# Entries of the dense and expert feed-forward: x turned from h in SBUF, branches ahead of the wait for the item table, router weights stationary

## The diff under test

The dense item 0 is turned by PE from XH, so the first gather goes; the counts of the gather's semaphore move with it. PE and ACT take their branch without the wait for `dest_ready`; in the expert branch they turn and copy the first item's x and wait after it. ACT waits for the last output projection instead, and both ACT and DVE split only the first half of the first w1/w3 chunk ahead of x, and the second half behind it. The logits are computed with the router's weights as the stationary operand (8 columns) and h turned as the moving one, giving 8 x 512; DVE copies them to SBUF (`logit_rows`) and PE turns them back to 128 x 8 per tile. `sel` and `sel_v` move to another place in SBUF.

```diff
-SLOTS_0, X_0, Y_0 = (DENSE_ITEMS + 1) * 16, (DENSE_ITEMS + 1) * 32, DENSE_ITEMS * 32 + 16
+SLOTS_0, X_0, Y_0 = (DENSE_ITEMS + 1) * 16, DENSE_ITEMS * 32, DENSE_ITEMS * 32 + 16
...
-    sel, s1 = place("sel", [P, NSEG, NSEG], at=o5)
-    sel_v = place("sel_v", [P, NSEG, NSEG], at=s1)[0]
...
+    sel, s1 = place("sel", [P, NSEG, NSEG], at=m6)
+    sel_v, s2 = place("sel_v", [P, NSEG, NSEG], at=s1)
+    logit_rows = place("logit_rows", [NE, SEQ], at=m7)[0]
...
# POOL, dense branch
                   fetch_slots(0)
                   pool.wait_ge(stored, 2 * NT * 16)
-                  gather()
                   with pool.Fori(0, DENSE_ITEMS) as i:
...
# PE
-                        last = mm(bank[2][:, t * NE:(t + 1) * NE], hT_f[:, k, tile[t]], router_sb[:, k, :],
+                        last = mm(bank[2][0:NE, tile[t]], router_sb[:, k, :], hT_f[:, k, tile[t]],
                                   start=k == 0, stop=k == KT - 1)
...
                 last.then_inc(logits_done, 1)
+                pe.wait_ge(logits_out, 1)
+                for t in range(NT):
+                    last = tr(bank[1][:, t * NE:(t + 1) * NE], logit_rows[:, tile[t]], ident[0:NE, 0:NE])
+                last.then_inc(logits_turned, 1)
                 pe.wait_ge(routed, 1)
...
             if do_ffn:
-              pe.wait_ge(dest_ready, 1)
               with pe.If(layer < 1):
...
                       if kk == 0:
-                          pe.wait_ge(x_gathered, 32 if i is None else (i + 1) * 32)
+                          if i is None:
+                              pe.wait_ge(h_ready, NT + NB)
+                          else:
+                              pe.wait_ge(x_gathered, i * 32)
...
-                              last = tr(b_[:, at:at + P], xblk[:, b, (2 * kk + k) * P:(2 * kk + k + 1) * P], ident[:])
+                              src = XH if i is None else xblk
+                              last = tr(b_[:, at:at + P], src[:, b, (2 * kk + k) * P:(2 * kk + k + 1) * P], ident[:])
...
                   for kk in range(KT // 2):
                       e_turn_x(0, kk)
+                  pe.wait_ge(dest_ready, 1)
...
# ACT
             if do_ffn:
-              act.wait_ge(dest_ready, 1)
               with act.If(layer < 1):
...
-                  split(0, 0, 0, (0, 1))
+                  act.wait_ge(unit_done, len(units) + NW_OUT * NT)
+                  split(0, 0, 0, (0,))
                   for kk in range(KT // 2):
                       heads_x(None, kk)
-                  split(0, 0, 0, (2,))
+                  split(0, 0, 0, (1, 2))
...
                   for kk in range(KT // 2):
                       e_heads_x(0, kk)
+                  act.wait_ge(dest_ready, 1)
                   act.wait_ge(stored, 2 * NT * 16)
...
# DVE
                 dve.wait_ge(logits_done, 1)
-                rlink(copy(lg[:].rearrange("p t e -> p (t e)"), bank[2][:, 0:NT * NE]))
+                copy(logit_rows[:], bank[2][0:NE, :]).then_inc(logits_out, 1)
+                dve.wait_ge(logits_turned, 1)
+                rlink(copy(lg[:].rearrange("p t e -> p (t e)"), bank[1][:, 0:NT * NE]))
...
-                  split(0, 0, (0, 1))
+                  split(0, 0, (0,))
                   for kk in range(KT // 2):
                       remainders_x(None, kk)
-                  split(0, 0, (2,))
+                  split(0, 0, (1, 2))
```

More of the change, by code:

```diff
@@ L322, in build_program @@
     assert m15 <= nc.sbuf_usable_end, (m15, nc.sbuf_usable_end)
+    sel, s1 = place("sel", [P, NSEG, NSEG], at=m6)
+    sel_v, s2 = place("sel_v", [P, NSEG, NSEG], at=s1)
+    logit_rows = place("logit_rows", [NE, SEQ], at=m7)[0]
+    assert s2 <= m7
     first_hot = place("first_hot", [P, NT, ITEM], at=m8)[0]
@@ L387, in build_program @@
     e_loaded2 = [sem(f"e_loaded2_{r}") for r in range(2)]
+    logits_out, logits_turned = sem("logits_out"), sem("logits_turned")
     blocks_zero, slot_iota_ready = sem("blocks_zero"), sem("slot_iota_ready")
```

## The computation

```python
for layer in range(DEPTH):                       # DEPTH = 2
    ...
    x = x + concat([o_nsa, o_ssd, o_fox]) @ w_out[layer]
    h = rms_norm(x, ffn_norm[layer])
    if layer % 2 == 0:                           # dense: w1, w3 1024 x 2816, w2 2816 x 1024
        x = x + (silu(h @ w1) * (h @ w3)) @ w2
    else:                                        # experts
        logits = h @ w_router                    # 512 x 8
        top_v, top_i = top_k(logits, 2)
        gates = softmax(top_v)
        # each token's row of h goes through its two experts, weighted by its gates
        x = x + moe_ffn(h, ...)
```

## Where the time went without the edit

| what | value |
|---|---|
| median of three runs | 2298.19 us |
| the profiled execution's own time | 2299.12 us |
| its span in the profile | 2297.5 us |
| PE busy, of the span | 2089.9 us, 91% |
| DVE busy | 1332.7 us, 58% |
| ACT busy | 1098.5 us, 48% |
| first dense matmul | 387.86 us |
| first expert matmul | 1206.45 us |
| PE busy from 363 to 388 us | 4.08 us, granted clock 0.56 |
| PE busy from 420 to 700 us | 279.02 of 280 us, granted clock 1.00 |
| PE busy from 1166 to 1194 us | 6.98 of 28 us, granted clock 0.50 |
| from 1207 to 1260 us | PE busy 53.00 of 53 us, DMA share 0.97 |

### One profiled run, no edit

One profiled execution on the slowest core, in us unless ns is written; L12 is line 12 of the kernel. 1 busy time (PEld: TensorE's weight loads), 2 busy tenths in 40 slices (PEclk: granted clock), 3 DMA queues, 4 the chain that ended last, 5 costly groups with the idle time before them and its releaser, 6 DMA issues.

```text
span 2297.5 us, 30731 instructions
## 1 busy us (share of the span) xinstructions
PE 2089.9 (91%) x10850; PEld 1749.7 (76%) x10851; DVE 1332.7 (58%) x1461; ACT 1098.5 (48%) x1244; POOL 225.7 (10%) x214
## 2 busy tenths in 40 slices
PE   6988986999999499888959999999999999999996
PEld 5975885888888389667948878878878878788785
DVE  4545553544544353465448765698866577655654
ACT  3442423433434333534227654577755476545543
POOL 2122001000100102310131000001010010000000
PEclk9997997999999689889959999999999999999998
DMA  8120027665663550200429975599975589854852
GB/s 187 60 65 1 1 74 275 210 204 171 200 202 129 101 139 29 65 1 1 175 91 357 323 274 188 172 390 338 387 280 204 197 303 328 301 183 161 289 183 66
DMA packets 237496, 419.51 MB, mean 183 GB/s; under 512 B 30996, under 2 KB 117088, under 8 KB 237408
## 3 DMA queue, kind: packets, MB, share of 16 engines
q1 hardware_dynamic: 231264, 405.73, 52.1%
q0 software_dynamic: 6144, 12.64, 2.4%
HBM read 407.48 MB, written 16.87 MB: 185 GB/s over the span
## 4 chain that ended last, share of the span: by engine, by line
PE 77%; DVE 9%; issue 5%; DMA 4%; ACT 4%; POOL 0%; DVEq 0%; ACTq 0%; SPq 0%; POOLq 0%
PE bank L900 19%; PE bank L901 18%; PE bank L902 18%; PE bank L1319 3%; PE bank L1320 3%; DMA b_e_w<-in_moe_w_dram 3%; DVE b_e_w_lo L2348 2%; PE bank L1086 2%; PE bank L1343 2%; PE bank L1344 2%; PE bank L1077 1%; PE bank L1009 1%; PE bank L1050 1%; ACT b_e_w_hi L1729 1%; PE bank L1068 1%
## 5 line engine op out<-in xcount | busy, mean ns | idle before, releaser
L2348 DVE TENSOR_TENSOR b_e_w_lo<-b_e_w,b_e_w_hi 128x2048 fp32r<-128x2048 f32 (+1 forms) x194 | 405.8, 2109 | 81.8 <-ACT b_e_w_hi L1729 81.3
L1729 ACT ACTIVATE b_e_w_hi<-b_e_w 128x2048 fp32r<-128x2048 f32 (+1 forms) x192 | 339.1, 1770 | 113.4 <-PE bank L902 75.2
L900 PE MATMUL bank<-b_e_w_hi,b_e_xT 128*128 128x512 f32 (+1 forms) x768 | 293.8, 383 | 10.9 <-DVE b_e_part L2383 8.5
L902 PE MATMUL bank<-b_e_w_hi,b_e_xT 128*128 128x512 f32 (+1 forms) x768 | 289.4, 377 | 0.0
L901 PE MATMUL bank<-b_e_w_lo,b_e_xT 128*128 128x512 f32 (+1 forms) x768 | 289.0, 376 | 0.0
L2354 DVE TENSOR_TENSOR b_e_w_lo<-b_e_w,b_e_w_hi 128x2048 fp32r<-128x2048 f32 (+1 forms) x96 | 202.4, 2108 | 47.3 <-ACT b_e_w_hi L1735 47.2
L1735 ACT ACTIVATE b_e_w_hi<-b_e_w 128x2048 fp32r<-128x2048 f32 (+1 forms) x96 | 170.3, 1774 | 81.5 <-PE bank L902 63.5
L900 PE MATMUL bank<-b_w_hi,b_hT_hi 128*128 128x256 f32 (+2 forms) x576 | 180.8, 314 | 2.8 <-DVE b_hT_lo L1854 2.8
L901 PE MATMUL bank<-b_w_lo,b_hT_hi 128*128 128x256 f32 (+2 forms) x576 | 181.0, 314 | 0.0
L900 PEld LDWEIGHTS bank<-b_e_w_hi,b_e_xT 128*128 128x128 f32 x768 | 146.7, 191 | 44.5 <-DVE b_e_w_lo L2348 10.2
L902 PE MATMUL bank<-b_w_hi,b_hT_lo 128*128 128x256 f32 (+2 forms) x576 | 180.2, 313 | 0.0
(11 more groups left out here) (413 smaller groups left out, 4053.8 us busy)
## 6 DMA issues: line engine op xcount, KB each, us to landing
b_e_w<-in_moe_w_dram SPq DMA_DIRECT2D x244, 1024.0 KB, 7.4
b_f_w<-in_ffn_w_dram SPq DMA_DIRECT2D x92, 512.0 KB, 5.0
b_e_w<-in_moe_w_dram SPq DMA_DIRECT2D x48, 512.0 KB, 4.0
b_f_w<-in_ffn_w_dram SPq DMA_DIRECT2D x23, 1024.0 KB, 4.8
b_w_raw<-in_w_in_dram SPq DMA_DIRECT2D x6, 1552.0 KB, 6.6
b_wo_raw<-in_w_out_dram SPq DMA_DIRECT2D x8, 1024.0 KB, 7.3
b_w_raw<-in_w_in_dram SPq DMA_DIRECT2D x4, 1560.0 KB, 8.4
b_w_raw<-in_w_in_dram SPq DMA_DIRECT2D x4, 1536.0 KB, 14.1
```

The costliest lines, as they stand in the source:

```text
L900: mm(dst, ah, bh, start=start, stop=False)
L902: return mm(dst, al, bh, start=False, stop=stop)
L1729: fn(e_w13_hi[:, q, :, 0:w], e_w13[:, q, :, 0:w], ACT.Copy).then_inc(f_hi, 1)
L2348: tt(e_w13_lo[:, q, :, 0:w], e_w13[:, q, :, 0:w], e_w13_hi[:, q, :, 0:w].bitcast(F32), ALU.subtract).then_inc(f_lo, 1)
```

## Measured

Run time went down by 0.94%.

The changed kernel takes 2274.56 us (median of 4 runs, 2269.72 to 2278.07) against 2296.65 us before (4 runs, 2291.94 to 2304.77): a ratio of 0.9906, with a 95% interval of 0.9888 to 0.9923. That is 22 us less. The profiled spans are 2274.0 us and 2297.5 us.

A forecast was written before the change was run, and what follows sets the result against it. PE was taken to bound the feed-forward stages between their entries, but to idle at both entries, where the change acts. 2298 - 14 (dense entry) - 4 (expert entry) = 2280 us, range 2271 to 2291.

The forecast's parts named there:

- The dense term: Dense entry: store and gather leave the path, first matmul at about 373.5 us instead of 387.86, 14 us earlier.
- the expert term: Expert entry: comparison some 2 us earlier, about 3 us saved behind the table, together 5; after weight transfers 4 us net.
- The step that failed: Expert entry, behind the table: PE's 5.42 us issue and part of the turns go, remainders still follow; about 3 us saved.
- The forecast's bad case: Logits and turns at half clock (+4 us), weight transfers cancel dense gain, PE longer at half clock: 2301 us; slower 0.03.

## Afterwards

### Why the prediction was right in its outcome, and what in it was off

The forecast was 2280 us (2271 to 2291); 2274.56 us were measured, inside the range and on the forecast side. The dense term was sized right; the expert term was too small by more than half.

**The main cause.** Most of the gain, 14.7 us, comes from the dense entry. The first dense item was gathered from memory though it was still in SBUF, and the first dense matmul waited for its store (4.52 us) and its gather (8.12 us), with 2.3 us between the two. Turned from SBUF it starts 10.84 us after the last residual addition instead of 25.54 us. With the gather alone put back into the changed kernel the distance was 25.65 us again and the kernel took 2289.31 us; with the dense entry alone it took 2281.72 us; the kernel before took 2293.84 us on the chip of these two. The prediction put the first matmul at 373.5 us, which is 11.2 us after the residual addition of its trace. The four remainders, two turns and two copies that it names are 6.0 us one after another, and it added 4.3 us for them without saying what overlaps; the trace has 4.0 us (370.12 to 374.16), so the size was right and its working incomplete.

**The gain was kept.** The prediction took the dense stage as limited by PE, so that an earlier start stays. It does: from the first dense matmul to the first of the logits, with the rest of the dense stage and the next mixer between them, it is 763.3 us after and 762.3 us before. The next weights, issued 1.5 us before the first matmul, came in time.

**The logits and the clock.** The prediction expected the clock to hold longer with 128 columns moving instead of 8. It did: the granted clock was 1.00 in the stretch of the logits against 0.56, with PE busy nearly all the time in both, 10.42 of 11 us and 16.84 of 17 us. In both kernels PE was idle for 0.90 us right ahead of this stretch; before, the clock fell 2.1 us into it. With the old form alone put back into the changed kernel the last 32 matmuls took 6.64 us again instead of 3.60. From their first matmul to their last the logits, with the turns between them, took 9.3 us instead of 15.8. Practically all of the 6.4 us is the clock: at the upper level the old form's matmuls started every 0.112 us and the new form's every 0.109 us, and at the lower level, where most of the old ones ran, every 0.214 us. The Trainium skill, "TensorE: Matmul & The Clock Gate" (What's actually happening), says that the reduced clock is the default and that activity releases it. The trace agrees in that the clock rises within the dense matmuls; here it fell while PE was busy by the profile.

**What held the table.** The prediction had 3 to 5 us for the logits, less 2 for copy and turns, and so about 2 us for the start of the comparison on DVE. The terms were 6.4 and 1.2 us, and the logits were back on DVE 5.2 us sooner. Yet the table came only 3.6 us earlier: POOL subtracts two parts of the first expert weights at the same time (8.95 us), and DVE's comparisons of two SBUF operands are held until POOL's instruction ends. Before, one was held (4.43 us); now that DVE comes earlier, two are (1.86 and 4.42 us). What reached the table is that POOL started sooner, 8.3 us after the first of the logits' matmuls instead of 11.6, because ACT's copies ahead of it stand behind PE's turns of h, which were faster too. With POOL's subtractions moved behind the table on DVE, each comparison took 0.19 us and the table was another 5.9 us earlier. The Trainium skill, "Advanced Engine Details and Errata" (GPSIMD Details), says that POOL shares a read and a write interface with DVE and conflicts with instructions of DVE that have two SBUF inputs. The trace agrees: the reduction ahead of the held comparisons, with one input, ran in 0.19 us while POOL was subtracting.

**The step that failed: from the table to the first expert matmul.** The prediction granted this about 3 us, on the ground that DVE's remainders still follow the table. It was 8.5 us (12.91 to 4.37). DVE's remainders do follow the table, but they start 0.70 us behind it and three of the four are done 1.7 us later; only PE was slow to reach its expert branch, 5.42 us after the table. With PE's wait moved just inside the branch its first turn came 0.05 us after the table, and the first matmul after 7.52 us; so 5.0 us were PE's way into the branch and 3.15 us the turns done ahead of the table (together 8.16 us, from 12.53 us with both waits put back ahead of the branches to 4.37 us). The Trainium skill, "Runtime: NRT & Kernel Launch" (Instruction fetch mechanics), says that a taken branch to a target outside the pages held must fetch them by DMA before execution goes on. The trace agrees: in the three kernels with the wait ahead of the branch a packet of 16,384 bytes on an instruction queue started 1.0 us after the table and took 2.2 to 2.6 us, and PE's first turn came 1.7 to 1.9 us behind it; in the changed kernel and in the one with the wait just inside the branch no such packet fell between the table and the first expert matmul. For which engine a packet is, the trace does not record.

**Given back.** The prediction allowed 2 us for the weight transfers. Against the kernel before, the first item took 102.7 us from its first matmul instead of 100.7, which is 2.0 us, but that the two agree is in part luck: the two kernels with the waits ahead of the branches that were run as experiments took 99.2 and 99.3 us for the same stretch, and against these 3.4 to 3.5 us are given back. The transfers of the second step's weights depend on the table and moved with it, not with PE; in the chain of the changed kernel they stand right behind the table (7.87 us) and ACT waits 6.09 us for them. With the turns put back behind the table the first matmul was 3.15 us later and the item's first output only 0.5 us. The expert part as a whole gave 3.6 + 8.5 - 2.0 = 10.1 us against the kernel before, and 8.3 us up to the first output against the kernel with the dense entry alone, where 4 were predicted.

**The forecast's bad case** had half clock for longer in the dense stage and weights that come too late; no sum stood behind its 2301 us. Neither showed: the clock rose 3.2 us after the first dense matmul (at 377.3 us), sooner than before (5.5 us, at 393.3).

**What stays open.** The sizes of the expert part come from traces, one execution each; the times separate the single expert parts only at the edge of their intervals. The stages ahead of the change start up to 5.4 us apart. The three executions that came latest (366.5 to 367.3 us at the last residual addition) had a granted clock of 0.74 to 0.75 from 280 to 320 us, the five others (362.0 to 363.6 us) one of 0.86 to 0.87; why it differs in code that is the same is not shown. Nor is what fills the 1.7 to 1.9 us from the end of the instruction packet to PE's first turn.

### What to carry to other kernels

Look for a tile that is stored and gathered again while it is still in SBUF: ahead of a stage that is limited by PE its round trip can count in full, as the 14.7 us did here. Put a branch, and all work that doesn't depend on the awaited value, ahead of the wait; then measure how much of it the next thing that does depend on it (here the weight transfers) takes back. Before shortening a chain on DVE, look at what POOL does beside it, because the chain may only come to stand longer in front of POOL's instruction, and look at what starts POOL: here the table moved by what POOL's start moved.

### What the runs showed of the hardware that was not expected

- PE needed 5.1 to 5.4 us from the release of its wait to its first instruction in the expert branch (three kernels), with a packet of 16,384 bytes on an instruction queue within that time, and 0.05 us once the branch had been taken ahead. DVE, going into its own expert branch at the same point, needed 0.70 us.
- PE was busy in 16.84 of 17 us with turns and matmuls of 8 moving columns and its clock fell to the lower level; with 128 columns moving in the same work it stayed at the upper one. At the upper level both forms started every 0.11 us.
- POOL's two 4.5 us subtractions hold DVE's two-operand comparisons for the rest of the running instruction each: 0.19 us became 1.86 and 4.42 us, and between the two POOL instructions one DVE instruction got through.
